# One-layer streaming encoder: per-head rows spread by transfers from memory, and squares of x as each tile lands

**Trace summary.** One profiled execution on the slowest core, in us unless ns is written; L12 is line 12 of the kernel. 1 busy time (PEld: TensorE's weight loads), 2 busy tenths in 40 slices (PEclk: granted clock), 3 DMA queues, 4 the chain that ended last, 5 costly groups with the idle time before them and its releaser, 6 DMA issues.

```text
span 2000.1 us, 28137 instructions
## 1 busy us (share of the span) xinstructions
PE 1879.3 (94%) x11723; PEld 1679.6 (84%) x11723; DVE 1241.1 (62%) x1437; ACT 1005.1 (50%) x999; POOL 100.9 (5%) x188
## 2 busy tenths in 40 slices
PE   6999999999999999999999999999988989898981
PEld 5999999999999999999999999998666666666650
DVE  4764634547645445664343445444799999999984
ACT  5333644653334433453334333333678787878761
POOL 3001011000000000000000000000100000000001
PEclk8999999999999999999999999999999999999996
DMA  6555554545444444445565675546599999999975
GB/s 165 160 155 139 148 143 126 144 128 146 121 123 132 118 133 132 122 119 166 150 166 150 171 194 159 157 127 240 230 375 421 399 411 398 419 394 410 402 305 157
DMA packets 379167, 422.83 MB, mean 211 GB/s; under 512 B 13823, under 2 KB 358747, under 8 KB 362969
## 3 DMA queue, kind: packets, MB, share of 16 engines
q1 hardware_dynamic: 369849, 385.55, 59.0%
q0 software_dynamic: 7504, 29.75, 4.2%
q10 hardware_dynamic: 1712, 6.04, 1.0%
HBM read 405.87 MB, written 15.45 MB: 211 GB/s over the span
## 4 chain that ended last, share of the span: by engine, by line
PE 79%; DMA 10%; DVE 5%; issue 3%; ACT 3%; ACTq 0%; POOL 0%; DVEq 0%; POOLq 0%; SPq 0%
PE bank L629 17%; PE bank L631 16%; PE bank L630 16%; DMA ring<-in_w_exp_gate 5%; DMA ring<-in_w_exp_down 4%; PE bank L931 3%; PE bank L932 3%; PE bank L933 3%; PE bank L685 3%; PE bank L789 2%; PE bank L791 2%; PE bank L790 2%; ACT w_high L1237 1%; DVE w_low L1788 1%; PE bank L737 1%
## 5 line engine op out<-in xcount | busy, mean ns | idle before, releaser
L1375 DVE TENSOR_TENSOR low<-ring,high 128x2048 fp32r<-128x2048 f32 x172 | 394.1, 2291 | 566.0 <-ACT high L1011 565.7
L629 PE MATMUL bank<-x_high,high 128*128 128x304 f32 x2160 | 662.6, 307 | 0.0
L631 PE MATMUL bank<-x_high,low 128*128 128x304 f32 x2160 | 652.0, 302 | 0.0
L1011 ACT ACTIVATE high<-ring 128x2048 fp32r<-128x2048 f32 x172 | 329.1, 1913 | 533.5 <-DMA ring<-in_w_in 317.8
L630 PE MATMUL bank<-x_low,high 128*128 128x304 f32 x1904 | 572.1, 300 | 0.0
L1788 DVE TENSOR_TENSOR w_low<-ring,w_high 128x2048 fp32r<-128x2048 f32 x192 | 430.8, 2284 | 22.2 <-ACT w_high L1237 21.4
L1237 ACT ACTIVATE w_high<-ring 128x2048 fp32r<-128x2048 f32 x192 | 363.3, 1922 | 98.0 <-DMA ring<-in_w_exp_gate 33.5
L629 PEld LDWEIGHTS bank<-x_high,high 128*128 128x128 f32 x2160 | 405.9, 188 | 5.0 <-issue 3.3
L631 PEld LDWEIGHTS bank<-x_high,low 128*128 128x128 f32 x2160 | 406.1, 188 | 0.0
L630 PEld LDWEIGHTS bank<-x_low,high 128*128 128x128 f32 x1904 | 358.5, 188 | 1.4
L904 PE MATMUL bank<-w_high,xs 128*128 128x512 f32 x512 | 210.5, 411 | 28.1 <-DVE xs L1799 12.4
(11 more groups left out here) (372 smaller groups left out, 2145.3 us busy)
## 6 DMA issues: line engine op xcount, KB each, us to landing
ring<-in_w_in SPq DMA_DIRECT2D x120, 1024.0 KB, 5.6
ring<-in_w_exp_gate SPq DMA_DIRECT2D x32, 2048.0 KB, 9.2
ring<-in_w_exp_up SPq DMA_DIRECT2D x32, 2048.0 KB, 10.9
ring<-in_w_exp_down SPq DMA_DIRECT2D x32, 2048.0 KB, 11.0
ring<-in_w_proj_rnn SPq DMA_DIRECT2D x20, 1024.0 KB, 6.1
ring<-in_w_proj_mlstm SPq DMA_DIRECT2D x16, 1024.0 KB, 6.1
ring<-in_w_out SPq DMA_DIRECT2D x16, 1024.0 KB, 6.1
slot_out<-HB POOLq DMA_DIRECT2D x16, 512.0 KB, 8.4
```

The costliest lines, as they stand in the source:

```text
L629: pe.matmul(dst, hi[:, k, :], rhs_high(k), start=(k == 0), stop=False)
L631: last = pe.matmul(dst, lo[:, k, :], rhs_high(k), start=False, stop=(k == KD - 1))
L1011: act.activation(high[n % 4], raw[n % 4], ACT.Copy).then_inc(t_split, 1)
L1375: v.tensor_tensor(low[n % 4], raw[n % 4], high[n % 4].bitcast(F32), ALU.subtract).then_inc(t_rest, 1)
```

**Old kernel.**

- median of 3 runs: 1998.38 us (1995.9 to 1998.81)
- profiled execution: 2001.61 us, span 2000.1 us
- mean granted TensorE clock: 0.976
- TensorE matmul busy: 1879.3 us, 94%
- VectorE busy: 1241.1 us, 62%
- ScalarE busy: 1005.1 us, 50%
- TensorE busy from 600 to 900 us: 300.00 of 300.00 us
- DMA share from 600 to 900 us: 0.47
- issue to landing of the large loads of x: 5.6 us (896 KB), 8.6 us (1024 KB), 9.5 us (256 KB), issued from 1.51 us on
- issue to landing of a weight chunk (1024 KB): 5.6 us, median of 120

**Task.**

```python
def rmsnorm(x, w):
    xf = x.astype(F32)
    xf = xf * lax.rsqrt(jnp.mean(xf * xf, axis=-1, keepdims=True) + EPS)
    return (xf * w.astype(F32)).astype(x.dtype)
...
    m = jnp.maximum(log_inter, jnp.max(log_w, axis=-1))
    w_intra = jnp.exp(log_w - m[..., None])
    w_inter = jnp.exp(log_inter - m)
    s = jnp.einsum('bthk,bshk->bhts', qf, kf) * w_intra
    num = jnp.einsum('bhts,bshv->bthv', s, vf) + jnp.einsum('bht,bthk,bhkv->bthv', w_inter, qf, C0)
    den = jnp.sum(s, axis=-1) + w_inter * jnp.einsum('bthk,bhk->bht', qf, n0)
    denom = jnp.maximum(jnp.abs(den), jnp.exp(-m))
    h = num / denom.transpose(0, 2, 1)[..., None]
```

**Patch.** In the heads the two rows of all heads are stored once to device memory (`m_rows`), and for every head two transfers on SyncE's queue spread a row over 128 partitions into `negb` and `expb`, two buffers each, issued just ahead of the load of chunk `HEAD0[h] + 3` (a chunk is asked for when the product four before it is done). The masks, the two products by ones and ScalarE's copy `es` are gone; the readers take `negb` and `expb`. At the start each tile's squares wait for that tile's transfers alone, a small square root stands ahead of them, and the products that stand for nothing are 8 before the transposes and 2, 2 and 6 after the tiles'.

```diff
--- before.py
+++ after.py
@@ -90,6 +90,7 @@
     w_ed = A["w_exp_down"][0].rearrange("e (p k) n -> p e k n", p=P)
 
     xn2_rows = nc.dram_tensor("xn2_rows", (T, DM), F32)
+    m_rows = nc.dram_tensor("m_rows", (2, NH, T), F32)
     slot_token = nc.dram_tensor("slot_token", (SLOTS + P, 1), I32)
     slot_out = nc.dram_tensor("slot_out", (SLOTS, DM), F32)
 
@@ -205,6 +206,7 @@
         zeros_i = sb("zeros_i", [P, (SLOTS + P) // P], I32)
         x2t = [AB[:, :, :].rearrange("p a b -> p (a b)")[:, j * T:(j + 1) * T] for j in range(4)]
         nst_rows = AB[:, GT - 1, 0:P]
+        negb, expb = ([AB[:, :, :].rearrange("p a b -> p (a b)")[:, (2 * c + a) * T:(2 * c + a + 1) * T] for a in range(2)] for c in range(2))
         iota_row = tri[:, CAP:CAP + P]
         rows = HBf[:, 0:DM]
 
@@ -292,7 +294,7 @@
         BDP = len(PIECES)
         VA_ROWS, VB_ROWS, VC_ROWS = 3 * KD + 4 * KR, CW * KR + KR, (CW - 1) * KR + NH
         NVEC, NPAR = 11, 3
-        WARM = 24
+        WARM, KEEP = 8, (2, 2, 6)
 
         RG0 = [18 + 9 * g for g in range(G)]
         HEAD0 = [60, 66, 72, 78, 84, 90, 94, 98, 102]
@@ -353,7 +355,8 @@
         gt_ready = sem("gt_ready")
         pe_scores = sem("pe_scores")
         sw_ready = sem("sw_ready")
-        es_ready = sem("es_ready")
+        m_stored = sem("m_stored")
+        mb_loaded = [sem(f"mb_loaded{a}") for a in range(2)]
         c0_loaded = sem("c0_loaded")
         pe_num = sem("pe_num")
         pe_kt = sem("pe_kt")
@@ -410,7 +413,8 @@
         h_steps = sem("h_steps")
         y_out = sem("y_out")
         y_free = sem("y_free")
-        x_loaded = sem("x_loaded")
+        x_loaded = [sem(f"x_loaded{i}") for i in range(3)]
+        X_PARTS = (2, 1, 2)
         ss_init = sem("ss_init")
         ss_done = sem("ss_done")
         var_ready = sem("var_ready")
@@ -530,9 +534,21 @@
                 w, c = (w_pm, n - N_PM) if n < N_OUT else (w_out, n - N_OUT)
                 return w[:, :, c * P:(c + 1) * P]
 
-            sp.wait_ge(x_loaded, 16 * 5)
+            for i in range(3):
+                sp.wait_ge(x_loaded[i], 16 * X_PARTS[i])
             for n in range(G_MOE):
 
+                if n == HEAD0[0] + 2:
+                    sp.wait_ge(row_exp, 1)
+                    sp.dma_start(m_rows[0], negM[0:NH]).then_inc(m_stored, 16)
+                    sp.dma_start(m_rows[1], expnm[0:NH]).then_inc(m_stored, 16)
+                for h in range(NH):
+                    if n == HEAD0[h] + 3:
+                        sp.wait_ge(m_stored, 32)
+                        if h >= 2:
+                            sp.wait_ge(h_ready, h - 1)
+                        sp.dma_start(negb[h % 2], bcast(m_rows[0, h])).then_inc(mb_loaded[h % 2], 16)
+                        sp.dma_start(expb[h % 2], bcast(m_rows[1, h])).then_inc(mb_loaded[h % 2], 16)
                 if n >= 4:
                     sp.wait_ge(groups_done, n - 3)
                 dst = ringf[:, n % 4 * CWORDS:(n % 4 + 1) * CWORDS]
@@ -659,6 +675,8 @@
                     last = pe.transpose(bank[1 + k % 7][:, t:t + n], xntok[0:n, i, k * P:(k + 1) * P], ident[0:n, 0:n])
                     if i == 2:
                         last.then_inc(x_transposed, 1)
+                for _ in range(KEEP[i]):
+                    pe.matmul(bank[0][:, 0:P], ones[:, :], before[:, :], start=True, stop=True)
             pe.wait_ge(t_rest, 1)
             for k in range(KD):
                 pe.wait_ge(xnt_ready, k + 1)
@@ -697,13 +715,11 @@
             def scores(h):
                 pe.wait_ge(sel_ready, h + 1)
                 for m, c, n, t in SC:
-                    pe.matmul(bank[4][0:m, c:c + n], HB[:, h, T + t:T + t + m], HB[:, h, t:t + n], start=True, stop=True)
-                pe.matmul(bank[5][:, 0:T], ones[0:NH, :], selM[0:NH], start=True, stop=True)
-                pe.matmul(bank[6][:, 0:T], ones[0:NH, :], selE[0:NH], start=True, stop=True).then_inc(pe_scores, 1)
+                    last = pe.matmul(bank[4][0:m, c:c + n], HB[:, h, T + t:T + t + m], HB[:, h, t:t + n], start=True, stop=True)
+                last.then_inc(pe_scores, 1)
 
             def numerators(h):
                 pe.wait_ge(sw_ready, h + 1)
-                pe.wait_ge(es_ready, h + 1)
                 pe.wait_ge(c0_loaded, (h + 1) * 16)
                 pe.wait_ge(dve_evac, 2 * h + 2)
                 for b, lt in ((5, None), (6, 0), (7, 1)):
@@ -981,10 +997,10 @@
 
             def load_x(done):
                 split = [(0, NM, P - NM), (P - NM, 0, P), (2 * P - NM, 0, PL)]
-                act.dma_start(xtok[0:NM, 0, :], A["meta_tokens"]).then_inc(done, 16)
+                act.dma_start(xtok[0:NM, 0, :], A["meta_tokens"]).then_inc(done[0], 16)
                 for i, (r, p0, n) in enumerate(split):
-                    act.dma_start(xtok[p0:p0 + n, i, :], A["x_prompt"][0, r:r + n, :]).then_inc(done, 16)
-                act.dma_start(xtok[PL:NL, 2, :], A["x_sample"][0]).then_inc(done, 16)
+                    act.dma_start(xtok[p0:p0 + n, i, :], A["x_prompt"][0, r:r + n, :]).then_inc(done[i], 16)
+                act.dma_start(xtok[PL:NL, 2, :], A["x_sample"][0]).then_inc(done[2], 16)
 
             load_x(x_loaded)
 
@@ -997,9 +1013,10 @@
                     act.dma_start(xtok[r0:r1, 2, X2C:DM], rows_[:, X2C:DM]).then_inc(xr_loaded, 16)
 
 
-            act.wait_ge(x_loaded, 16 * 5)
             act.wait_ge(ss_init, 1)
+            act.activation(small[:, 18:19], small[:, 18:19], ACT.Sqrt)
             for i, (t, n) in enumerate(TT):
+                act.wait_ge(x_loaded[i], 16 * X_PARTS[i])
                 act.activation(junk[0:n], xtok[0:n, i, :], ACT.Square, accum_out=small[0:n, i:i + 1]).then_inc(ss_done, 1)
                 act.wait_ge(ss_done, i + 1)
             act.wait_ge(var_ready, 1)
@@ -1080,10 +1097,8 @@
 
             def weights_of(h):
 
-                act.wait_ge(pe_scores, h + 1)
-                act.activation(es, bank[6][:, 0:T], ACT.Copy).then_inc(es_ready, 1)
                 act.wait_ge(d_ready, h + 1)
-                act.activation(small2[:, :], bank[5][:, TP:T], ACT.Exp, bias=hb16[:, h + NH:h + NH + 1]).then_inc(wi_ready, 1)
+                act.activation(small2[:, :], negb[h % 2][:, TP:T], ACT.Exp, bias=hb16[:, h + NH:h + NH + 1]).then_inc(wi_ready, 1)
                 for i, (rows_, c, n, t) in enumerate(SC):
                     last = act.activation(dw[0:rows_, c:c + n], dw[0:rows_, c:c + n], ACT.Exp, bias=gtok[0:rows_, i, h:h + 1])
                 last.then_inc(w_ready, 1)
@@ -1507,16 +1522,16 @@
             def select(h):
                 if h > 0:
                     v.wait_ge(cn_ready, h + 1)
-                v.tensor_scalar(selM[0:NH], negM[0:NH], ident[0:NH, h:h + 1], None, ALU.mult)
-                v.tensor_scalar(selE[0:NH], expnm[0:NH], ident[0:NH, h:h + 1], None, ALU.mult)
                 v.tensor_scalar(n0b, ones[:, :], vec[:, V_N0 + h:V_N0 + h + 1], None, ALU.mult).then_inc(sel_ready, 1)
 
             def decay_weights(h):
+                v.wait_ge(mb_loaded[h % 2], 32 * (h // 2 + 1))
+                nm = negb[h % 2]
+                v.tensor_tensor(dw[:, 0:TP], nm[:, 0:TP], tri[:, 0:TP], ALU.add)
+                v.tensor_tensor(dw[:, TP:2 * TP - P], nm[:, P:TP], tri[:, 0:TP - P], ALU.add)
+                c = SC[2][1]
+                v.tensor_tensor(dw[0:NL, c:c + NL], nm[0:NL, 2 * P:T], trl[:, :], ALU.add).then_inc(d_ready, 1)
                 v.wait_ge(pe_scores, h + 1)
-                v.tensor_tensor(dw[:, 0:TP], bank[5][:, 0:TP], tri[:, 0:TP], ALU.add)
-                v.tensor_tensor(dw[:, TP:2 * TP - P], bank[5][:, P:TP], tri[:, 0:TP - P], ALU.add)
-                c = SC[2][1]
-                v.tensor_tensor(dw[0:NL, c:c + NL], bank[5][0:NL, 2 * P:T], trl[:, :], ALU.add).then_inc(d_ready, 1)
                 v.wait_ge(wi_ready, h + 1)
                 v.tensor_tensor(small2[:, :], small2[:, :], HB[:, h, TP:T], ALU.mult)
                 v.wait_ge(w_ready, h + 1)
@@ -1525,8 +1540,7 @@
 
             def divide(h):
                 v.wait_ge(pe_num, h + 1)
-                v.wait_ge(es_ready, h + 1)
-                step(v.scalar_tensor_tensor(out=rd, in0=bank[5][:, 0:T], scalar=-1.0, in1=es, op0=ALU.mult, op1=ALU.max))
+                step(v.scalar_tensor_tensor(out=rd, in0=bank[5][:, 0:T], scalar=-1.0, in1=expb[h % 2], op0=ALU.mult, op1=ALU.max))
                 step(v.tensor_tensor(rd, rd, bank[5][:, 0:T], ALU.max))
                 step(v.reciprocal(rd, rd))
                 v.tensor_tensor(hh[:, 0:T], bank[6][:, 0:T], rd, ALU.mult)
```

**Predicted.** The prediction took TensorE to bound the kernel where the change acts, its matmuls following without a gap through the head stage. Savings of 9.5 (heads) + 4 (start) + 5.5 (clock) = 19 us gave 1979 us, range 1971 to 1988.

**After the run.** Change in run time: -1.1%.

The changed kernel takes 1974.71 us (median of 5 runs, 1974.36 to 1982.83) against 1998.81 us before (5 runs); the ratio is 0.9886, with a 95% interval of 0.9853 to 0.9918. Measured again on another occasion it was 1980.3 us (4 runs) against 1999.1 us, ratio 0.9898 [0.9879, 0.9918]. So it is faster by about 1.1%.

A forecast was written before the change was run, and what follows sets the result against it.

The forecast's parts named there:

- Heads: In the head stage, removing two products that occupy TensorE 1.21 us a head gives 9.7 us over eight heads; counted 9.5.
- Nothing charged for the transfers: Head transfers, 0.3 MB a head, are issued ahead of use; a held-up chunk has about two products of slack: no cost.
- The feared outcome: Broadcasts on the weight queue hold each head's next chunk beyond its slack, 3 us or more a head: about 2005 us.
- Start: At the start, earlier squares and table load bring some 4 plus 1.3 us forward; the first product moves about 4 us.
- the limit that it named: At the start, the first weight chunk's low half needs that chunk in memory, asked for no earlier than before.
- Clock: From 28 to about 45 us, granted clock 0.50; if it holds, about 8 us return: 6 in 10, counted 5.5.
- Sum: Whole kernel: 9.5 + 4 + 5.5 = 19 us saved, thus 1979 us; 1985 without the clock.

**Why the prediction was nearly right, and which terms were off.**

The main cause of the outcome, a kernel 1.1% faster, is that TensorE gets through its work ahead of the expert stage 21.4 us sooner, by the traces: 9.7 us less for products in the heads, 7.1 us less in the first weight chunk, which now runs at a granted clock of 1.00 and not 0.50, and 4.6 us of earlier start. The two parts of the change were shown one by one: with the start's part alone the first chunk was done 11.7 us earlier (ratio 0.9925, 0.9899 to 0.9950), with the heads' part alone their stretch took 9.7 us less (ratio 0.9940, 0.9915 to 0.9966).

- **Heads, 9.5 us forecast: right.** The two products by ones held TensorE for 1.21 us a head, by the distance from their first start to the next weight product; eight heads make 9.7 us, and the stage became 9.7 us shorter (850.3 to 840.6 us). With the two products put back and read by nobody, while the transfers still fed the heads, the stage took 850.2 us. So the gain is their time on TensorE and not the copy, the masks or the waits that went with them.
- **Nothing charged for the transfers: right.** The sixteen transfers of 152 KB landed in 4.8 us in the median (4.3 to 5.7), the DMA share of the stage rose from 0.47 to 0.50, and TensorE stayed busy 391.74 of 392.00 us. The feared outcome, 3 us of waiting a head and 2005 us in all, did not come.
- **Start, 4 us forecast: 4.6 us, and the limit that it named was near but did not bind.** The forecast cut about 5.3 us of earlier squares and table load to 4, because the first weight chunk would hold up its low half. The squares ended 3.89 us earlier (18.57 to 14.68) and a table load of 1.28 us left the path; VectorE's and ScalarE's small steps took 0.37 us more between them, so the scaling of x began 4.80 us earlier (20.59 to 15.79), and it took 4.47 us instead of 4.28. The chunk was in memory by 18.23 us and its rounded copy done at 20.14; the scaling ended at 20.26, and the low half was made right behind it. So VectorE's scaling was the last to end, by 0.12 us (by 0.06 in the second trace of the changed kernel): had all of the 5.3 us come forward, the chunk would have limited the gain to about 4.7 us (an estimate, 24.80 less 20.14). No run divides the squares from the table load. ScalarE's table load is a fixed price: the Trainium skill, "ScalarE: Activation LUTs", section "What ACT_TABLE_LOAD costs", states about 1283 ns for a load whatever the set. The trace agrees: 1.28 us for each load. Before the change there were two, at 3.63 us under the transfers of x and at 18.85 us on the path; with the small square root ahead of the squares there is one, at 3.56 us. The same section adds some 1380 ns for a drain, and that does not show here: before the change the square root began 1.57 us after ScalarE had ended its squares, load included.
- **Clock, 5.5 us forecast as an average: 7.1 us, and this is the term that was off.** The forecast took 8 us at 6 chances in 10, which is 4.8 and not the 5.5 that it counted, and an average of a clock that holds and one that does not is a time that neither gives; with the clock held its own terms add up to 21.5 us, thus 1977 us, against 21.4 us in the traces. It also had the first product at the half clock, while in the kernel before that product still took 0.38 us, as after the change, and the clock fell at about 28.2 us. And it left open which part holds the clock: it named spread products and a shorter wait together. With the filling products taken out of the changed kernel, the squares early as they were, the granted clock fell to 0.50 and the second chunk came 7.6 us later. With the filling products alone added to the kernel before, it stayed at 1.00 and the second chunk came 6.9 us earlier (ratio 0.9954, 0.9937 to 0.9971). So the wait need not be shortened by earlier squares, and earlier squares alone did not hold the clock in the trace, though one of the five executions without filling products, 1977.94 us at a mean clock of 0.982, looks as if it held. In the three traces with a fall TensorE had transposes with gaps and then an idle time of 2.10 or 2.20 us ahead of the first product; in the five with the gaps filled, which all show 1.00, that idle time was 0.56 us or less. No run tells the short gaps from the long one. In line with this, the Trainium skill, "TensorE: Matmul & The Clock Gate", section "A second HAM failure mode: psum-queue depth-cycling", tells of short idle times between groups of matmuls, often enough repeated, that bring the half clock; here the pauses between the groups of transposes were short too (0.34 to 0.45 us), but the pause of some 2 us behind them was not, and the clock fell once, to 0.50, and did not swing.
- **Sum, 19 us forecast.** The traces give 21.4 us for the code that was changed, as all three terms were sized too small, by 2.4 us together, and the medians 24.1 us at first and 18.8 us when measured again. The two traced executions of the changed kernel differ by 6.8 us (1973.0 and 1979.8 us), and all of it lies in the expert stage, where the same code spent 613.8 us once and 620.7 us the other time. So the medians hold 21.4 us of the change and some microseconds of that spread, and part of how near 1979 us came to them is luck. What makes the expert stage vary was not tried.

**What to carry to other kernels.**

Where an engine is without idle time, price each of its instructions by the distance between starts, times how often it runs: here that sum held to a tenth of a microsecond, and the work moved to a transfer queue with room cost nothing. Look at what TensorE does just before its first long run of products: here short gaps and an idle time of some 2 us went ahead of a half clock that cost 7 us, and ten cheap products placed in them, at no cost to the path that can be seen, took that back. Compare kernels by marks inside the trace when a later stage varies by an amount of the order of what the change is worth.

**What the runs showed of the hardware that was not expected.**

The half clock lasts far longer than the pause ahead of it. In the kernel before an idle time of 2.10 us was followed by a granted clock of 0.50 from about 28 to 45 us, although TensorE's records leave no gap in that time:

```profile
26.00:28.00 2.00, 0.34 (x2) 0.37 (x3) 2.00 (x4) 2.00 (x6) 2.00 (x4) 1.00 1.20 288
28.00:30.00 2.00, 2.00 (x10) 1.56 (x9) 2.00 (x5) 2.00 (x3) 2.00 (x5) 0.56 1.35 197
...
44.00:46.00 2.00, 2.00 (x12) 2.00 (x11) 0.74 (x2) 1.98 (x2) 0.00 (x0) 0.67 0.00 0
```

With the filling products taken out of the changed kernel it lasted from about 25 to 42 us, and with the heads' part alone from about 27 to 47 us. In all three the stretch holds the transposes that go between the products of the first chunk, and the clock came back only behind the last of them: their last group started at 42.08, 36.88 and 42.69 us, and the full clock was back at about 45.3, 42.5 and 47.5 us. With the gaps filled, the same mix of products and transposes ran at 1.00 from its start to its end. No run leaves the transposes out, so that they keep the clock down is a guess.

The column of the granted clock can't be trusted for the first products. Windows of 1 us in the kernel before, with the first products that stand for nothing (from 14.73 us on):

```profile
15.70:16.70 1.00, 1.00 (x7) 1.00 (x6) 0.00 (x0) 0.97 (x3) 0.00 (x0) 1.00 1.17 315
```

```profile
18.70:19.70 1.00, 1.00 (x11) 1.00 (x10) 0.07 (x1) 0.85 (x1) 1.00 (x3) 1.00 1.20 291
```

Both read 1.00, but of the same products (each leaves two records) 7 records start in one microsecond and 11 in the other. Their weight loads of 128 columns took 333 ns in the median up to 17 us and 192 ns from 18.5 us on; in the stretch at 0.50, from 30 to 42 us, the loads for two of the three products of a group took 333 and 330 ns too. So TensorE began slowly and came to full speed at about 18 us, whatever the column says. In the changed kernel, too, 7 records start from 15.70 to 16.70 us, and 11 from 18.70 to 19.70 us, there of transposes and filling products. So there the 8 products ahead of the transposes were enough to come to full speed.
